# A decoder layer on eight cores: SyncE fetches the weight slabs, the opening and the norms are re-ordered, and eleven slabs are cast from DRAM to DRAM early

## The edit

1. **Opening.** The four squares of block 0 write to scratch of their own (`S(i)`) and no longer wait for a transpose; VectorE's scaling takes over that wait. The norm's steps are interleaved; `k2` stands behind `bi` 1, the part of `k1` and `k2` that concerns lambda becomes a step `lam`. `k5` is split: G, then the state matmuls `sxm` 0, then Tp. `sxa`, `sxb` stand ahead of `lt` 2, 3, and `k6` behind `g0` 3.
2. **Second gate of block 0.** A new step `h0` does the matmuls and tanh of gate_b during the opening, into buffers of its own (`gate1`); `mg0` keeps only the matmul with w_b_out and the merge.
3. **Slabs.** SyncE issues every fetch, at the step that frees the slot. GpSimd issues every cast (up to four steps behind that step) and every copy (four steps ahead of the first use, after waiting for the slab to land). Each slot has one semaphore for either kind.
4. **Ahead.** Eleven entries (the six of the second down half, w_ple, the four of w_ple_gate) are cast by GpSimd from `wall` straight to `w_bf`, at the steps `ri` 0 to 7, `sym` 0 and 1 and `k6` of block 0. In block 0 they are then fetched like any later slab, after all eleven have landed.
5. **Norms and later blocks.** `nt` 1 stands ahead of `we` 3. `ffh` is cut in four: columns 1 and 2, then column 0, of each half of the tokens, with `nt` 2 and 3 behind the first piece. `pe`, `pq`, `pa` move from D7 to D10 to D2, D3, D8 and D9, and no longer wait for `gle`, whose scratch is now `xnf` (`gl_tmp`). Block 1's steps stand later beside block 0, those of S5 most; `glm`, `gle` of the next block at D5 to D7 (D6 to D8 beside block 0) instead of D4 to D6. The two `ua` slabs of blocks 2 and 3 are taken ahead of `pg`. `sym` alternates between its two groups.

```diff
+HALF_COLS = ((1, 2), (0,))
+AHEAD = tuple(range(E_DN + 6, E_DN + 12)) + (E_PL,) + tuple(range(E_PG, E_PG + 4))
...
-    for kind, i in (("init", 0), ("k1", 0), ("xq", 0), ("xs", 0), ("xt", 0), ("k2", 0), ("xq", 1), ("xs", 1), ("xt", 1), ("xq", 2), ("xs", 2), ("xt", 2), ("xq", 3), ("xs", 3), ("xt", 3),
-                    ("ua", 0), ("ua", 1), ("bi", 0), ("ua", 2), ("ua", 3), ("bi", 1), ("ub", 0), ("ub", 1), ("k2a", 0), ("lc", 0), ("lc", 1), ("cv", 2), ("k3", 0), ("cv", 2),
+    for kind, i in (("init", 0), ("k1", 0), ("xq", 0), ("xq", 1), ("xs", 0), ("xq", 2), ("xt", 0), ("xs", 1), ("xq", 3), ("xt", 1), ("xs", 2), ("xt", 2), ("xs", 3), ("xt", 3),
+                    ("lam", 0), ("ua", 0), ("ua", 1), ("bi", 0), ("ua", 2), ("ua", 3), ("bi", 1), ("k2", 0), ("ub", 0), ("ub", 1), ("k2a", 0), ("lc", 0), ("lc", 1), ("k3", 0),
...
-        for i in range(4):
-            at.setdefault(f"D{7 + i}", []).extend((("pe", b, i, 0), ("pq", b, i, 0), ("pa", b, i, 0)))
+        for i, slot in enumerate(("D2", "D3", "D8", "D9")):
+            at.setdefault(slot, []).extend((("pe", b, i, 0), ("pq", b, i, 0), ("pa", b, i, 0)))
...
         beside("W3")
-        add("ffh", b, 0)
+        add("ffh", b, 0, 0)
         add("nt", b, 0, 2)
         add("nt", b, 0, 3)
-        add("ffh", b, 1)
+        add("ffh", b, 0, 1)
+        add("ffh", b, 1, 0)
+        add("ffh", b, 1, 1)
...
+        if kind == "pg" and i == 0 and b + 2 < NB:
+            for q in range(2):
+                add(("ua", b + 2, q), E_UA + q, 2048, ("ua", b + 2, 2 * q + 1))
...
+    for n in range(NSLOT, len(slabs)):
+        end = slab_end[n - NSLOT]
+        free = dn_steps[end - 1] if isinstance(end, int) else step_of[end]
+        if n in copied or slabs[n][0] < 0:
+            begun[n] = min(free + 4, max(used[n] - 1, free))
+            cast_at.setdefault(begun[n], []).append(n)
+        else:
+            fetch_at.setdefault(free, []).append(n)
+    for n in copied:
+        put_at.setdefault(max(used[n] - 4, begun.get(n, -4) + 4), []).append(n)
...
+            def fetch(n):
...
+                entry, size = slabs[n]
+                slot_free(e, n)
+                if entry in AHEAD:
+                    e.wait_ge(dahead, 16 * len(AHEAD))
+                else:
+                    slot, k = copy_of[entry]
+                    e.wait_ge(dcopy[slot], 16 * k)
+                e.dma_start(out=slots[n % NSLOT][:, 0:size], in_=wb_d[entry][:, 0:size]).then_inc(dfetch[n % NSLOT], 16)
...
+                elif b == 0 and (kind in ("ri", "sym") or kind == "k6"):
+                    entry = AHEAD[i if kind == "ri" else 8 + i if kind == "sym" else 10]
+                    e.dma_start(out=wb_d[entry], in_=wall_d[entry]).then_inc(dahead, 16)
...
-                for k in issue_at.get(n, []):
+                for k in put_at.get(n, []):
+                    entry, size = slabs[k]
+                    e.wait_ge(*landed(k))
+                    e.dma_start(out=wb_d[entry][:, 0:size], in_=slots[k % NSLOT][:, 0:size]).then_inc(dcopy[k % NSLOT], 16)
+                for k in cast_at.get(n, []):
                     issue(k)
...
+                elif kind == "h0":
+                    dense(("gb", b, i), slab(("gb", b, i // 2)), (i % 2) * 1024, 128, 8, lambda k: blk(hm[b % 2], k))
...
                 elif kind == "mg0":
-                    dense(("gb", b, i), slab(("gb", b, i // 2)), (i % 2) * 1024, 128, 8, lambda k: blk(hm[b % 2], k))
...
-                    if i >= 2:
+                    if b > 0 and i >= 2:
                         e.wait_ge(*fill_of(("xT", b, i - 2)))
...
-                    e.activation(out=xn[i % 2], in_=xs, func=AF.Square, accum_out=stat[:, i:i + 1]).then_inc(xq_a, 1)
+                    e.activation(out=xn[i % 2] if b > 0 else S(i).bitcast(BF16), in_=xs, func=AF.Square, accum_out=stat[:, i:i + 1]).then_inc(xq_a, 1)
```

More of the change, by code:

```diff
@@ L178, in groups_of @@
         "g0": [("ga", b, i)],
+        "h0": [("gb", b, i)],
         "pa0": [("pa", b, i)],
-        "mg0": [("gb", b, i), ("pb", b, i)],
+        "mg0": [("pb", b, i)],
         "wo": [("wo", b, i)],
         "nt": [("nT", b, i, j)],
-        "ffh": [(name, b, c) for c in range(3) for name in ("fg", "fu")] if i == 0 else [],
+        "ffh": [(name, b, c) for c in (HALF_COLS[j] if kind == "ffh" and i == 0 else ()) for name in ("fg", "fu")],
         "ffm": [("fg", b, i), ("fu", b, i)],
@@ L187, in groups_of @@
         "pg": [("pg", b, i)],
-        "k5": [("G", q) for q in range(4)] + [("Tp", q) for q in range(8)],
+        "k5": [("G", q) for q in range(4)] if i == 0 else [("Tp", q) for q in range(8)],
     }.get(kind, [])
@@ L273, in slab_table @@
         elif kind == "ffh" and i == 0:
-            for c in range(3):
+            for c in HALF_COLS[j]:
                 add(("ff", b, c), E_FF + c, 2048, ("fu", b, c))
@@ L309, in uses_of @@
     if kind == "ffh":
-        return [("ff", b, c) for c in range(3)]
+        return [("ff", b, c) for c in HALF_COLS[j]]
     if kind == "ffm":
@@ L366, in build_nc @@
     roots = {step: n for n, step in enumerate(step for step in steps if step[0] in ROOTS)}
-    issue_at = {}
-    for n in range(NSLOT, len(slabs)):
-        end = slab_end[n - NSLOT]
-        issue_at.setdefault((dn_steps[end - 1] if isinstance(end, int) else step_of[end]) + 2, []).append(n)
+    first_use = {}
+    for n, step in enumerate(steps):
+        for key in uses_of(*step):
+            first_use.setdefault(key, n)
     copy_of, copied, copies, put_at = {}, {}, [0] * NSLOT, {}
-    first_use = {}
-    for n, (kind, b, i, j) in enumerate(steps):
-        for key in uses_of(kind, b, i, j):
-            first_use.setdefault(key, n)
     for key, n in slab_of.items():
         entry = slabs[n][0]
-        if entry >= 0 and entry not in copy_of and entry not in CONV:
+        if entry >= 0 and entry not in copy_of and entry not in AHEAD:
             copies[n % NSLOT] += 1
@@ L552, in root_of, with landed, slot_free @@
             return root_p, 2 * roots[(kind, b, i, j)] + 2
+        def landed(n):
+            kept, slot, k = landing[n]
+            return (dcast if kept else dfetch)[slot], 16 * k
+        def slot_free(e, n):
+            end = slab_end[n - NSLOT]
+            if isinstance(end, int):
+                e.wait_ge(dn_pe, end)
+            else:
+                e.wait_ge(*fill_of(end))
+            if n - NSLOT in copied:
+                e.wait_ge(dcopy[n % NSLOT], 16 * copy_of[copied[n - NSLOT]][1])
         @block.sync
         def sp(e):
+            def fetch(n):
[3 more added lines that the diff above has]
+                    e.wait_ge(dahead, 16 * len(AHEAD))
+                else:
+                    slot, k = copy_of[entry]
+                    e.wait_ge(dcopy[slot], 16 * k)
+                e.dma_start(out=slots[n % NSLOT][:, 0:size], in_=wb_d[entry][:, 0:size]).then_inc(dfetch[n % NSLOT], 16)
             for n, (kind, b, i, j) in enumerate(steps):
                 t0 = b * TB
[L558 to L561 removed]
                 if kind == "init":
@@ L611, in sp @@
                     e.dma_start(out=out_d[t0 + i * 128:t0 + (i + 1) * 128, :], in_=xr_tile(i)).then_inc(dout[i], 16)
+                for k in fetch_at.get(n, []):
+                    fetch(k)
             for tt in range(4):
```

157 lines of the change are left out of this document (77 added, 80 removed), and 29 rows, old and new, of tables (at, out).

## What the kernel has to compute

```
h = rms_norm(x, g_mix);  z = h @ w_in + b_in        # u_a 512, u_b 1024, gate_a 1024, gate_b 1024
y_a = s5(u_a)             # complex diagonal state space model, 32 groups, gelu, gated by w_glu
y_b = rglru(u_b)          # depthwise causal conv of 4, gates r and i (block-diagonal), linear scan
merged = sigmoid(gate_a) * (y_a @ w_a_out) + sigmoid(gate_b) * (y_b @ w_b_out)
x = x + merged @ w_o
h2 = rms_norm(x, g_ffn)
x = x + (silu(h2 @ w_ffn_gate) * (h2 @ w_ffn_up)) @ w_ffn_down      # hidden width 2816
gate_p = sigmoid(rms_norm(x, g_ple_gate) @ w_ple_gate + b_ple_gate)
x = x + gate_p * rms_norm(p @ w_ple, g_ple)
return rms_norm(x, g_final)
```

## Baseline

| | |
|---|---|
| time, median of 3 runs | 1327.72 us (1318.34 to 1330.16) |
| the profiled execution | 1316.66 us |
| its span on the slowest core (5) | 1315.1 us (cores 1287.8 to 1315.1) |
| mean granted TensorE clock, core 5 | 0.912 |
| busy: TensorE, VectorE, ScalarE, GpSimd | 1052.8, 644.8, 505.6, 269.3 us |
| DMA moved | 205.88 MB; HBM read 193.79, written 45.61 MB |
| fetches slot<-w_bf | 192 (512 KB, six of 256 KB), 4.8 us to landing |
| casts slot<-wall | 64, 10.3 us to landing |
| copies w_bf<-slot | 64, 11.3 us to landing |

### Profiler output for the unedited kernel

The page is one execution under the profiler, slowest core; times in us unless marked ns, Lnnn a source line. Parts: engine busy times, 40 slices in busy tenths (PEclk is TensorE's granted clock), DMA queues, the critical chain, the costliest instruction groups (busy, mean ns, idle before and its releaser), DMA issues.

```text
span 1315.1 us, 17959 instructions; the slowest of 8 cores (1287.8 to 1315.1 us)
## 1 busy us (share of the span) xinstructions
PE 1052.8 (80%) x5632; PEld 496.5 (38%) x5632; DVE 644.8 (49%) x959; ACT 505.6 (38%) x727; POOL 269.3 (20%) x479
## 2 busy tenths in 40 slices
PE   0635549887787848899998989898988989989985
PEld 0222224353233313344543434344534434454432
DVE  5396856245627215474574354463774354322135
ACT  2545352334444215323575244223855142221123
POOL 4112011211112212211221242111213132111121
PEclk9867569998878979898998999989998999999998
DMA  8883176999957795853442544834433447354421
GB/s 181 128 199 52 22 189 154 214 219 236 219 117 177 158 246 173 235 190 96 147 165 90 144 168 119 301 114 139 151 107 106 143 145 288 112 170 151 144 88 65
DMA packets 94827, 205.88 MB, mean 157 GB/s; under 512 B 41936, under 2 KB 46096, under 8 KB 94736
## 3 DMA queue, kind: packets, MB, share of 16 engines
q0 software_dynamic: 37568, 133.81, 39.6%
q1 hardware_dynamic: 56736, 70.34, 17.9%
q10 hardware_dynamic: 432, 0.59, 0.2%
HBM read 193.79 MB, written 45.61 MB: 182 GB/s over the span
## 4 chain that ended last, share of the span: by engine, by line
PE 50%; DVE 15%; issue 11%; DMA 8%; ACT 8%; POOL 3%; SPq 3%; DVEq 1%; ACTq 0%; POOLq 0%
PE ps L722 26%; PE ps L891 4%; DMA w_bf<-slot 4%; PE ps L834 3%; PE ps L871 3%; PE ps L846 3%; PE ps L861 3%; DVE lcx L1225 2%; PE ps L796 2%; PE ps L793 1%; DMA u_rows<-w 1%; PE ps L729 1%; ACT hm L902 1%; DVE h L1066 1%; POOL A L690 1%
## 5 line engine op out<-in xcount | busy, mean ns | idle before, releaser
L722 PE MATMUL ps<-h,slot 128*128 128x512 bf16 x1216 | 282.6, 392 | 4.8 <-DVE hid L1355 2.6
L722 PE MATMUL ps<-hm,slot 128*128 128x512 bf16 x896 | 226.2, 404 | 22.8 <-ACT hm L902 22.8
L642 POOL DMA_DIRECT2D slot<-w_bf x192 | 104.1, 543 | 395.1 <-PE ps L722 285.8
L722 PEld LDWEIGHTS ps<-h,slot 128*128 128x128 bf16 x1216 | 121.3, 101 | 158.8 <-issue 27.0
L1355 DVE TENSOR_TENSOR hid<-ftmp,ps 128x512 bf16<-128x512 f32 x88 | 59.8, 684 | 177.4 <-ACT ftmp L902 100.2
L722 PEld LDWEIGHTS ps<-hm,slot 128*128 128x128 bf16 x896 | 90.3, 103 | 142.2 <-issue 53.0
L902 ACT ACTIVATE hid<-ps,hcol 128x512 f32<-128x512 f32 x64 | 43.4, 686 | 127.3 <-PE ps L722 127.3
L642 POOL DMA_DIRECT2D slot<-wall x64 | 34.9, 550 | 269.3 <-DMA w_bf<-slot 167.1
L861 PE MATMUL ps<-slot,hid 128*128 128x512 bf16 x384 | 88.2, 387 | 0.0
L902 ACT ACTIVATE ftmp<-ps 128x512 f32<-128x512 f32 x88 | 51.6, 597 | 83.2 <-PE ps L722 68.8
L902 ACT ACTIVATE hm<-ps,hcol 128x512 f32<-128x512 f32 x48 | 31.5, 686 | 126.2 <-POOL A L690 74.5
(11 more groups left out here) (172 smaller groups left out, 1414.6 us busy)
## 6 DMA issues: line engine op xcount, KB each, us to landing
slot<-w_bf POOLq DMA_DIRECT2D x186, 512.0 KB, 4.8
slot<-wall POOLq DMA_DIRECT2D x62, 512.0 KB, 10.3
w_bf<-slot SPq DMA_DIRECT2D x62, 512.0 KB, 11.3
x_res<-x SPq DMA_DIRECT2D x16, 512.0 KB, 9.3
out<-x_res SPq DMA_DIRECT2D x16, 512.0 KB, 4.7
stmp<-x SPq DMA_DIRECT2D x12, 512.0 KB, 8.2
gB<-gains SPq DMA_DIRECT2D x8, 512.0 KB, 8.3
u_rows<-w SPq DMA_DIRECT2D x8, 256.0 KB, 8.1
```

The lines of the kernel that those rows point to most:

```text
L642: e.dma_start(out=slots[n % NSLOT][:, 0:size], in_=src[:, 0:size]).then_inc(dslab[n % NSLOT], 16)
L722: mm = e.matmul(bank, lhsT=w[:, c0 + k * step:c0 + k * step + 128], rhs=rhs(k), start=(k == 0), stop=(k == kt - 1))
```

## A guess before measuring

VectorE's chain was taken to bound the opening, DMA block 0 and matmuls the rest. Block 0 ending at 464 instead of 536 us (-72) and -8 later gave -80: 1247 us, range 1208 to 1297.

## Measured

Run time went down by 5.6%.

The changed kernel takes 1261.42 us (median of 4 runs, the fastest 1248.55) against 1325.87 us for the kernel before on the same chip. Two of the four (1385.1 and 1269.23 us) and one beside them (1378.42 us) ran with cores of one half of the chip at a lower granted clock; the others give a ratio of 0.944, 95% interval 0.936 to 0.953, from two runs of the changed kernel. That ratio times 1325.87 is 1252 us. The profiled execution took 1253.62 us, its span on the slowest core (1) is 1252.1 us, 63 us less than before where -80 was forecast; by the mean over the cores it is 72 us less. The forecast was wrong in where most of it comes from.

A forecast was written before the change was run, and what follows sets the result against it.

The forecast's parts named there:

- Opening order: Opening: separate squares and later angle tables start the projection at about 28 instead of 40.4 us; -12, bounds -4 to -13.
- End of the opening: Start of block 0's output projection: 223 us instead of 251, -28, from the opening's changes and a shorter mg0.
- the charge of +5 us: Opening: slabs queue behind the eleven early DRAM to DRAM casts; +5 us, bounds 0 to +15.
- rival C: SyncE's in-order queue becomes the bound, fetches waiting behind bi or bo: slower, 1344 at three quarters exposed; chance 0.05.
- FFN stretch of block 0: Block 0, output projection to end of first down half: 178 us against 204, bounds 165 to 200.
- that is why block 0 starves: Block 0: a new slab costs 5.15 us of DMA, while TensorE needs 3.44 us for an FFN slab.
- a floor of 162 us beside 161: Block 0, output projection to first down half's end: TensorE needs 162 us, DMA at least 161; 178 taken.
- Rest of block 0: Block 0 after its first down half: 63 us instead of 81, as eleven casts and copies become fetches, 39 us less DMA.
- Queues: Block 0: moving copies to GpSimd and fetches to SyncE closes DMA holes at 370 to 390 and 420 to 440 us.
- Blocks 1 to 3: Later blocks: FFN first-half order, moved pe and S5 output order together give -2 to -3 per block, -8 in all.
- D: Opening: the early casts come late, at 160 to 200 us, and only trade crowded stretches; -56, 1271 us, chance 0.12.
- A: DMA keeps block 0: early casts delay the opening's slabs; opening -8, first half 195, rest 70; 1295 us, chance 0.16.

The follow-up runs named there:

- no copies: Changed kernel without 28 of block 0's 53 slab copies, later blocks fetching other entries (wrong result, same traffic there): ratio 0.941 to the kernel before.
- copies back, x first: Changed kernel with SyncE copying each new slab at its first use, and block 1's first two x tile loads ahead of SyncE's first fetch: ratio 0.945.
- x first: Changed kernel with the loads of block 1's first two x tiles moved directly behind the opening's second S5 output step: ratio 0.948.
- three casts late: Changed kernel with the early casts issued at 139 and 152 us moved behind the z_rows writes: 0.948; together with block 1's x loads moved earlier, 0.943.
- both queues back: Changed kernel with GpSimd issuing fetches two steps behind the freeing step and SyncE copying at first use, as before: ratio 0.941.
- the copies back: Changed kernel with SyncE copying each new slab at its first use, fetches left on SyncE: ratio 0.945, also 0.945 with block 1's x loads earlier.

## Review

### Why the prediction was right and wrong

**Opening order (forecast -12, and -8 for Tp and the scan's order).** The sum at s_out came out at -22 (forecast -20 for the two, and 122 us, which was met), its split did not: with only the norms and k2 put back, s_out is at 144.4, and Tp's new place gains nothing there. The step that failed is the value of -12 with its bound of -13 for this part; why it is worth more than the 15 us by which the projection moves, no run shows. Taken up to the output projection the part is worth 12 to 21 us (255.2 against 243.7 and 234.5).

**End of the opening (forecast -28 at the output projection).** It was -12, the mean over cores. The step that failed is the charge of +5 us for slabs that queue behind the casts: TensorE waited for no slab there, and the volume was as forecast (189 us of DMA, 183 forecast). Late were the 32 KB rows of z_rows and, by the order on SyncE, the x loads. Three casts or the copies away from the z_rows step, and it takes 5.3 to 5.7 or 8 to 11 us instead of 13 to 33. No run isolates what a DRAM to DRAM cast costs the engines. (The 358 GB/s of the Trainium skill, HBM Reference, stand in its section Specifications (TRN2).) I had named the queue risk for bi and bo of later blocks (rival C), and not for xl in the opening. Each of the two waits hides the other, so undoing one shows little.

**FFN stretch of block 0 (forecast -26).** It was -2, a miss of 24 us; only that of blocks 1 to 3 is larger. The step that failed is "that is why block 0 starves": the price of a slab in DMA was set against TensorE's time for it, and then a floor of 162 us beside 161 was taken from block 1. The prediction shows no waits of TensorE in this stretch. The trace of the kernel before has them (core 5, 251 to 425 us; the two largest in total):

```profile
PE ps L722 <- ACT hm L902: 18.0, 4, 9.6
PE ps L846 <- ACT h L902: 5.1, 2, 3.4
```

None of its waits there ends with a DMA. (ScalarE's work may hang on one in turn; but with the copies gone its share is the same, 30.9 us.) The stretch from the output projection to the first down matmul, means over the cores (us; clock is the granted share):

| kernel, block | length | TensorE busy | waits for ScalarE | for VectorE | for a slab | clock |
|---|---|---|---|---|---|---|
| before, 0 | 173.9 | 138.3 | 28.2 | 7.0 | 0 | 0.89 |
| before, 1 | 125.9 | 113.2 | 11.9 | 0.6 | 0 | 0.96 |
| changed, 0 | 172.2 | 135.6 | 30.8 | 2.2 | 5.4 | 0.88 |
| changed, 1 | 119.1 | 110.7 | 7.7 | 0.6 | 0 | 0.97 |
| no copies, 0 | 163.4 | 132.0 | 30.9 | 2.2 | 0 | 0.90 |
| copies back, x first, 0 | 183.3 | 136.6 | 36.5 | 6.1 | 5.7 | 0.87 |

Freed of 28 copies, 49 us of DMA by the earlier trace rows, block 0 still needs 44 us more than block 1. Of these, 23 are waits for ScalarE. Beside block 0's FFN stand block 1's first S5 half and its second up to the output step, in line on TensorE behind a chain of VectorE, ScalarE and GpSimd; block 1's FFN has only the second half of block 2's beside it. That this order is the cause of the waits is argued from the program; block 1's steps in other places were not tried. Another 21 are busy time, from some 105 more matmuls and a lower clock, which no run separates. DMA is worth 9 us at most, of which 5.4 are waits for slabs. Three experiments started the stretch 5 to 16 us earlier and it grew by 4 to 11: with x first, alone and with three casts late, by longer waits for slabs, with the copies back by waits for ScalarE and VectorE. With both queues back it started 10 us earlier and did not grow, so this giving back is no rule.

**Rest of block 0 (forecast -18).** -25 on the slowest cores. The early casts are all of it (33 us in the down stage without them, 18 when added to the kernel before). Block 0's last gate matmul ends at 489.8 in the mean, outside the forecast's 450 to 480. DMA volume was the reason given, 39 us of it; the run without them adds a second, the S5 output step, which takes 20 to 31 us among casts and copies and 6 without.

**Queues (forecast: holes close, inside the -26).** Worth nothing: 0.941 with both back, 0.945 with the copies back. The holes only moved; that slots now wait for a TensorE that itself waits is a reading, not shown by a run. A window of the changed kernel, core 1, with the share of 0.26 beside 3.48 us of TensorE (answer to the last of the earlier trace rows):

```profile
380.00:390.00 10.00, 3.48 (x48) 2.13 (x48) 7.06 (x12) 1.75 (x3) 5.61 (x7) 0.67 0.26 66
```

The Trainium skill, DMA: Bandwidth & Descriptors, Issuing engines are not separate DMA queues, says that another issuer saves only issue time; I had set that rule aside by the row of held copies. Its result, about 0, is what the runs gave. What the issuer does decide is who waits behind it: roots on GpSimd (13 us), x loads on SyncE.

**Blocks 1 to 3 (forecast -8).** -35.5: 14.8, 14.3 and 6.4 us. The experiments account for 12.5 by the S5 output order (forecast 0 to -1 each) and 11.1 by the order at ffh (forecast 2 to 3 per block, measured 2.8 to 5.4). The wait for a fetch at the head of blocks 1 and 2, taken at 0, went from 4.6 and 4.5 us to 2.3 and 2.0 in the mean over the cores, 5 us together; some 7 us stay open. These are the waits at the head of block 2 on core 0, before and after, where the fall was among the largest (on core 3 it rose from 3.6 to 4.4):

```profile
PE ps L722 <- DMA slot<-w_bf: 5.7, 1, 5.7
```

```profile
PE ps L769 <- DMA slot<-w_bf: 1.4, 1, 1.4
```

The step that failed here is the 0 to -1 us for the order of the S5 output matmuls: they were priced by count, and the change between products of 128 and of 64 rows, 123 to 173 ns each time, was in no term. Halving the number of such changes is most of what made each step 2.5 us shorter. The Trainium skill, TensorEngine Tiling (Array Packing), Key Properties, says that different tiles can execute their weight loads and matmuls in parallel; the starts 3 to 5 ns apart at different halves agree with it. That alone is the smaller part of the gain, some 43 of 328 ns per six matmuls.

**The sum.** -12 (forecast -28), -2 (-26), -23 for the rest of block 0 by the means over cores (-18), -35.5 (-8): -72 against -80. Two misses of 16 and 24 us were made up by one of 27 and one of 5. So the time lay in the range in good part by luck: of the four terms only the rest of block 0 came out near its size and for its reason.

**Rivals.** C did not come: TensorE waited 11.3 us for SyncE's fetches in the whole span. D did not: the casts landed early. A's picture of the opening (-8) and of the first half (195; 205 measured) was nearer than mine, though not for its reason, DMA; its picture of the rest (70; 56 measured) farther.

### What to carry over

Before calling a stage starved by DMA, read what TensorE's waits there end with. A steady stage shows the floor of another only if both carry the same steps beside the matmuls. Two waits in a row on one path may have to be removed together before either shows, and even then the next stage may take the gain back: read where the second stage ends, not only where the first does. Put matmuls of the same number of rows next to each other, and among those of 64 rows alternate between the halves of the array; going back on this cost the changed kernel as much as going back on the eleven early casts (0.967 and 0.963 against 0.944).

### What was unexpected of the hardware

- A change between matmuls of 128 and of 64 rows costs TensorE 168 to 173 ns from start to start (123 to 135 at a granted clock of 1.00, the others at 0.50), where the next matmul of the same kind starts after 47 to 48 (38 to 39), and its partner at the other half of the array 3 to 5 ns after it. The 384 matmuls of the S5 output take 24.2 us in the order with two changes per six, and 43.4 to 44.4 in the order with four.
- A few small DMAs can take long among large ones. Eight writes of 32 KB, up to the issue of their read-back, took 5.3 to 5.7 us in a quiet stretch, 13 to 33 among casts and copies of 512 KB in the changed kernel's opening, and 20 to 31 in block 1 of the kernel without early casts. On core 1, SyncE's issuing of the eight took 14.5 us in the one case and 4.6 in a quiet stretch.
- The eight cores of one execution, with the same program, started the output projection 221.5 to 241.0 us into their spans.
